# Both halves of x first on one queue, conv taps and state rows behind weight unit 3, 26 constant products ahead of tile 0, and conv taps spread between the early low parts

### What does this kernel compute?

```python
h = rmsnorm(x, g_mix)
z = h @ w_in + b_in                   # GLU halves | u, v | two branch gates
glu = a_lin * sigmoid(a_gate)
ya = silu(layernorm(depthwise_causal_conv(concat(state, glu), width 31))) @ w_a_out
yb = (gelu(u) * chunk_mix(layernorm(gelu(v)))) @ w_b_out
m = sigmoid(g_a) * ya + sigmoid(g_b) * yb
x = x + m @ w_o
x = x + square(relu(rmsnorm(x) @ w_ff1)) @ w_ff2
x = x + sigmoid(rmsnorm(x) @ w_pg + b_pg) * (p @ w_pe)
y = rmsnorm(x)                        # D_MODEL 1024, D_FF 4096, C_A 1024, C_B 1536
```

### What was edited?

- SyncE issues both halves of x, one behind the other, ahead of the first weights; ScalarE no longer issues the second half behind its load of cols.
- SyncE issues the conv taps and the state rows behind weight unit 3 instead of unit 2.
- TensorE runs 26 products of constants instead of 20 ahead of tile 0 (L594 to L595).
- VectorE makes the low parts of the first split unit first, then waits for taps and state rows and places the state rows; of the taps of feature tiles 0 and 1, one pair runs ahead of each of the four later early units, instead of seven pairs (three ahead of the first split unit's low parts, four behind them). The number of taps is the same in all.

```diff
-WARM_UP = 20
+WARM_UP = 26
...
+TAPS_BEHIND = 3
...
         @block.sync
         def _(sp):
             load_x(sp, 0)
+            load_x(sp, 1)
             for piece in range(2 * PIECEWISE):
...
                 sp.dma_start(weights[:, c % SLOTS, :], io["weights"][c - PIECEWISE]).then_inc(w_loaded[c % SLOTS], 16)
-                if c == PIECEWISE:
+                if c == TAPS_BEHIND:
                     sp.dma_start(taps[:, :, :], io["taps"]).then_inc(taps_loaded, 16)
                     sp.dma_start(state_rows, io["state"]).then_inc(hist_loaded, 16)
...
             act.dma_start(cols[:, :], io["cols"]).then_inc(cols_loaded, 16)
-            load_x(act, 1)
...
-            dve.wait_ge(taps_loaded, 16)
-            dve.wait_ge(hist_loaded, 16)
-            dve.tensor_copy(glu[:, :, SAMP:SAMP + HIST], state_rows.rearrange("p (k t) -> p k t", k=KD)).then_inc(hist_placed, 1)
-            dve.wait_ge(hist_placed, 1)
-
...
-            dve.wait_ge(taps_loaded, 16)
-            taps_of((0, 1), 3)
             low_half(0, 0)
             low_half(0, 1)
-            taps_of((0, 1), 4)
+            dve.wait_ge(taps_loaded, 16)
+            dve.wait_ge(hist_loaded, 16)
+            dve.tensor_copy(glu[:, :, SAMP:SAMP + HIST], state_rows.rearrange("p (k t) -> p k t", k=KD)).then_inc(hist_placed, 1)
+            dve.wait_ge(hist_placed, 1)
             for q in range(1, N_EARLY):
+                taps_of((0, 1), 1)
                 for part in range(2):
                     low_half(q, part)
                     early_sum(EARLY_TILES[2 * q - 2 + part])
...
-            taps_of((0, 1), TAPS - 13)
+            taps_of((0, 1), TAPS - 6 - (N_EARLY - 1))
```

### What did one profiled run look like?

One profiled execution on the slowest core, in us unless ns is written; L12 is line 12 of the kernel. 1 busy time (PEld: TensorE's weight loads), 2 busy tenths in 40 slices (PEclk: granted clock), 3 DMA queues, 4 the chain that ended last, 5 costly groups with the idle time before them and its releaser, 6 DMA issues.

```text
span 291.2 us, 6698 instructions; the slowest of 8 cores (289.4 to 291.2 us)
## 1 busy us (share of the span) xinstructions
PE 279.8 (96%) x2634; PEld 272.7 (94%) x2634; DVE 253.4 (87%) x503; ACT 205.1 (70%) x413; POOL 97.7 (34%) x116
## 2 busy tenths in 40 slices
PE   8899999999899998999999999999999999999892
PEld 8799899999899998999999999999999999999891
DVE  1479999999999599989479989999999999885884
ACT  3456799997959736967067793959688686784583
POOL 1073365986690061001134551453524000112100
PEclk9999999999999999999999999999999999999999
DMA  6999999999999999999999999999999999998001
GB/s 143 309 336 326 335 329 333 328 256 342 317 312 348 333 341 344 321 293 329 334 341 321 305 329 331 333 342 309 329 335 318 334 345 335 335 331 300 12 2 74
DMA packets 13711, 87.16 MB, mean 299 GB/s; under 512 B 1648, under 2 KB 2416, under 8 KB 3824
## 3 DMA queue, kind: packets, MB, share of 16 engines
q1 hardware_dynamic: 12384, 84.51, 87.8%
q10 hardware_dynamic: 1296, 2.23, 3.0%
HBM read 85.13 MB, written 1.60 MB: 298 GB/s over the span
## 4 chain that ended last, share of the span: by engine, by line
DVE 42%; PE 30%; DMA 10%; ACT 7%; issue 6%; POOL 3%; DVEq 0%; POOLq 0%; ACTq 0%
DVE w_lo L1078 24%; PE acc L508 18%; DMA weights_ring<-weights_in 7%; PE acc L533 7%; PE acc L541 4%; DVE acc L1070 3%; DMA x<-x_in 3%; ACT w_hi L707 3%; DVE halves L1275 3%; DVE relu L1280 2%; ACT vn L799 2%; DVE vsq L1003 1%; DVE f L1155 1%; POOL h_hl L942 1%; DVE rstd L1021 1%
## 5 line engine op out<-in xcount | busy, mean ns | idle before, releaser
L1078 DVE SCALAR_TENSOR_TENSOR w_lo<-weights_ring,w_hi 128x1024 f16<-128x1024 f32 x94 | 116.7, 1276 | 7.0 <-ACT w_hi L707 7.0
L707 ACT ACTIVATE w_hi<-weights_ring 128x1024 fp32r<-128x1024 f32 x94 | 93.6, 1046 | 15.5 <-DMA weights_ring<-weights_in 11.5
L508 PE MATMUL acc<-h,weights_ring 128*128 128x132 f32 (+1 forms) x608 | 71.1, 276 | 0.0
L508 PEld LDWEIGHTS acc<-h,weights_ring 128*128 128x128 f32 x608 | 70.0, 189 | 0.0
L1070 DVE SCALAR_TENSOR_TENSOR acc<-glu,pt,acc 128x128 f32<-128x128 f32 x145 | 38.3, 344 | 0.0
L533 PE MATMUL acc<-f_hl,w_hi 128*128 128x264 f32 x256 | 35.4, 290 | 0.2 <-DVE f L1155 0.2
L533 PE MATMUL acc<-xg_hl,w_hi 128*128 128x264 f32 x224 | 33.9, 293 | 0.1
L533 PEld LDWEIGHTS acc<-f_hl,w_hi 128*128 128x128 f32 x256 | 32.2, 189 | 0.4 <-POOL f_hl L965 0.4
L965 POOL TENSOR_TENSOR f_hl<-f,f_hl 128x264 fp32r<-128x264 f32 x16 | 19.1, 1195 | 34.1 <-ACT f L868 34.1
L533 PEld LDWEIGHTS acc<-xg_hl,w_hi 128*128 128x128 f32 x224 | 28.8, 189 | 0.3 <-DVE relu L1280 0.3
L738 ACT ACTIVATE prod<-glu,pt 128x128 f32<-128x128 f32 x90 | 28.7, 390 | 0.0
(11 more groups left out here) (153 smaller groups left out, 442.3 us busy)
## 6 DMA issues: line engine op xcount, KB each, us to landing
weights_ring<-weights_in SPq DMA_DIRECT2D x77, 1024.0 KB, 17.7
weights_ring<-first_tiles_in SPq DMA_DIRECT2D x4, 512.0 KB, 10.2
v_out<-v_kept SPq DMA_DIRECT2D x1, 792.0 KB, 21.8
wm<-ws_t_in ACTq DMA_DIRECT2D x1, 512.0 KB, 9.8
bs_p<-bs_p_in ACTq DMA_DIRECT2D x1, 512.0 KB, 18.9
x<-x_in SPq DMA_DIRECT2D x1, 324.0 KB, 5.0
x<-x_in ACTq DMA_DIRECT2D x1, 324.0 KB, 8.5
y_out<-m SPq DMA_DIRECT2D x1, 264.0 KB, 2.1
```

The source lines that it names most:

```text
L508: last = pe.matmul(bank(j, n), w, operand(k), start=k == 0, stop=k == depth - 1)
L707: act.activation(high, raw, ACT.Copy, scale=UP).then_inc(w_hi_done, 1)
L1078: dve.scalar_tensor_tensor(out=lower, in0=raw, scalar=UP, in1=high.bitcast(F32), op0=ALU.mult, op1=ALU.subtract).then_inc(w_lo_done, 1)
```

### How long did it take before?

| what | us |
|---|---|
| time, median of 3 runs | 291.75 (291.69 to 292.01) |
| the profiled execution's own time | 292.93 |
| its span, slowest core (core 7) | 291.2 |
| spans of the 8 cores | 289.4 to 291.2 |
| TensorE busy | 279.8 (96%) |
| VectorE busy | 253.4 (87%) |
| ScalarE busy | 205.1 (70%) |
| GpSimd busy | 97.7 (34%) |
| bytes moved | 87.16 MB, mean 299 GB/s |

### What happened to the run time?

The edit cost 7.2% of the run time.

The changed kernel takes 312.63 us (median of 6 executions, 312.26 to 313.18) against 291.86 us (291.69 to 292.06, 6 executions): ratio 1.0716, 95% interval 1.0701 to 1.0731. It is 7% slower, and the span of the slowest core of the profiled execution, core 3, is 310.5 us. The ratios given with the experiments further down are of executions in which the clock did not fall.

A forecast was written before the change was run, and what follows sets the result against it. The prediction took the DMA stream of weights, its bytes unchanged, to bound the kernel. Only its start could move, so 0 to 0.4 us sooner, most likely 0.2, gave 291.5 us, 8 times in 10 between 290.3 and 292.4.

The forecast's parts named there:

- TensorE gains 0.5 to 1.5 us by 45 us; the taps put off are as long later, where VectorE has a little slack: First 45 us: TensorE's early waits shrink, gaining 0.5 to 1.5 us; the postponed taps take equally long later on VectorE.
- little of that should reach the end: Kernel end: of TensorE's early gain only 0 to 0.4 us arrives, most likely 0.2 us.
- The whole sum: Whole kernel: 0 to 0.4 us sooner, most likely 0.2, giving 291.5 us.
- The strongest way to the slow side: Constants and later first weights hold tile 0 beyond 10.5 us, postponed taps delay the norm of v: end at 292.5 us.
- The start: Up to the first norm product: x's second half at about 7 us instead of 9.80, TensorE 0.2 to 0.3 us ahead.
- The wait of 0.57 us at 29 us: TensorE's wait for a low part at 29.54 us goes, as the low parts move up by one to two microseconds.
- Little of that reaches the end, since the weights land by the bytes ahead of them.: Weight stream to the end: bytes are unchanged, so only the stream's start can move, worth at most 0.4 us.

### Why was the prediction wrong?

**The cause of the slowdown.** The change brings TensorE to the tiles of v, and then to the product that forms the norm of v, 1.6 us sooner (the middle of the eight cores), but VectorE's total of the squares of v, which that product needs, only 0.3 us sooner. TensorE's wait for it, at 76 to 79 us, grows from 0.80 us on every core to 1.3 to 2.2 us. Some 4 to 5 us after that wait the granted clock of one or more pairs of cores falls from 1.00 to 0.81, and on the profiled core it stays there from 82 to 242 us. TensorE gets 14% less done there (from 84 to 240 us 1314 instructions in the trace, where a core that kept its clock has 1533), and the core ends 19 to 20 us later. Three runs show that TensorE's idle time there is the cause: with the wait shortened to 0.43 us at most, by moving the norm product one tile back and with all the rest of the change in place, the kernel took 293.58 us (before, beside it, 293.24 us); with the wait filled by eight useless products it took 293.00 us (before, beside it, 293.38 us); and the kernel before, with only five taps moved so that its wait grew from 0.80 to 1.31 us, took 313.52 us.

**"The most likely time is 291.5 us, 290.3 to 292.4."** Wrong, by 21 us. What failed is the step from "TensorE gains 0.5 to 1.5 us by 45 us; the taps put off are as long later, where VectorE has a little slack" to "little of that should reach the end". It let an early gain run into a fixed wait and counted what becomes of it in microseconds of that wait alone. The gain turned into idle time of TensorE at the norm of v, and the clock did the rest. The whole sum was worked out at a clock of 1.00, as the page before shows it; nothing in it asked whether the change makes a place where the clock can fall. The worst that it named for this stretch was an end at 292.5 us; the clock made it 312.63 us.

**The strongest way to the slow side** was that the taps of the convolution, put off behind the early low parts, delay the norm of v, 292.5 us. The place was right: VectorE has no idle time there any more, and with its new order alone in the kernel before, the wait grew to 1.53 to 2.22 us. But the norm came earlier, not later (76.67 us against 77.74 for the total on one core), and the harm was not in the norm's time but in TensorE standing idle before it.

**The start.** The forecast was the second half of x at about 7 us, VectorE's total near 10 us, the end of the constant products at 10.0 us and the first norm product near 12.3 us, worked out from rows of core 7. Measured on core 7: 6.49, 9.16, 10.02 and 12.07 us. These steps held; the norm product came 0.45 us sooner there, and 0.7 us in the middle of the eight cores, where 0.2 to 0.3 us were forecast. By 41 us TensorE was 1.4 us ahead on core 7 and 1.6 us in the middle, at the upper end of the 0.5 to 1.5 us. The wait of 0.57 us at 29 us went, as forecast.

**"Little of that reaches the end, since the weights land by the bytes ahead of them."** The conclusion holds where the clock holds: with the norm product one tile back the changed kernel is at 1.0013 of before (0.9983 to 1.0043), though its TensorE is 1.4 us ahead at 41 us (the middle of the cores). The reason given for it is not shown. The traces show the gain gone much earlier than the end of the stream. In the changed kernel the norm product of v starts at 77.8 us on the middle core, and at 78.1 us before, so all but 0.3 us had been given back at that one wait. With the norm product one tile back that wait is 0.43 us at most, but on all eight cores TensorE then waits 1.04 to 1.07 us for ScalarE at 91 to 93 us and 0.62 us at 94 to 95 us, which it did not before. The next wait that both kernels have, for a low part, ends at 114.1 us on the middle core, against 113.8 us before: nothing of the gain is left.

**The level of 0.81.** In every trace with a long fall the fallen cores stand at a granted clock of 0.81. The Trainium skill, "TensorE: Matmul & The Clock Gate", Part 1: The HAM clock gate, describes a third state beside the two levels: a peak-current limit that holds a die's matmuls at 13/16 of the clock once three of its cores run dense matmuls, as long as the load lasts. The level agrees with the 0.81 here. The rest differs in the executions of 312 to 314 us: all eight cores run dense matmuls from 9 us on at a granted clock of 1.00, the fall comes after a wait, it takes pairs of cores and not a die, and it ends at 242 us with TensorE still busy on every side of that moment. The measurement decides. By that page's rule taken alone, the kernel before would run at 0.81 throughout, which its row of 9s does not show. Three of the rarer executions (332.13, 332.21 and 333.95 us, of three different kernels) are nearer to it: in them all four cores of one die have a mean clock of 0.81 to 0.83 over the whole execution. No trace of one is there.

**What stays open.** Two kinds of wait did not bring the fall, each seen in one trace: 1.37 to 2.27 us at 25 us on five cores of the kernel before with only the loads and the constant products changed, and 1.04 to 1.07 us at 91 to 93 us on all eight cores of the changed kernel with the norm product one tile back. Why 1.3 us at 78 us does bring it, why the same wait leaves some pairs of cores alone, and what sets the clock to 0.81 is not shown. All eight cores have the wait at the norm of v within some 2 us of each other, counted from each core's first instruction; whether that matters was not tried.

### What carries over to other kernels?

When an early part is made faster, follow each engine to the next wait that joins them and work out how long the fast one will stand idle there: a gain on one engine that another doesn't share becomes idle time. In a kernel that keeps TensorE of all cores busy, such a wait can cost far more than its own length, so put other products ahead of it, or move the waiting product behind the next independent tile; both took the 20 us away here, though neither made the kernel faster than before. Moving work of the engine waited for (here a few taps) behind the sum should do it too, which no run tried. And read the granted clock per core, not only on the slowest: two cores at 0.90 among six at 0.99 name the cause before any other row does.

### What did the runs show of the hardware?

- The granted clock has a level of 0.81 beside 1.00 and 0.50. It began 4 to 5 us after a TensorE wait of 1.3 to 2.2 us, on both cores of a pair, and lasted about 160 us in each of the three traces that have it (82 to 242 us on core 3 of the changed kernel, 83 to 243 us on core 4 of the kernel before with the longer wait and on core 4 of the one with VectorE's new order alone), while TensorE was busy without a pause.
- The same wait was followed on other cores by a clock of 0.50 for about 3 us (cores 0, 1 and 5 of the changed kernel, whose waits were 2.05 to 2.23 us), and on others by nothing. Those 3 us left the span of such a core at 290.9 to 291.3 us.
- Waits of 1.37 to 2.27 us at 25 us on five cores, and of 1.04 to 1.07 us at 91 to 93 us on all eight, were followed by a clock of 1.00.
- The choice of pair differs from execution to execution: in the six of the changed kernel 1, 2, 3 or 4 of the four pairs fell.
- Eight products of constants (1.95 us) ahead of the wait did as eight of activations: of ten executions each, none took 312 to 314 us. Two of the ten with constants took 334 and 335 us.
